# Chunk state tables of a hybrid pooling and state-space block, built from on-chip column tables on GpSimd and transposed by TensorE, in place of two broadcast loads per group quad

## The chip, the cores and the metric

One Trainium2 chip, eight cores, one program on all of them. Each core computes the whole recurrence over all tokens for the states it needs and the output of its own 128 of the 1024 latent tokens; there is no traffic between the cores. The metric is the device time in microseconds of the slowest core. TensorE (PE) multiplies, PEld is its weight load, VectorE is DVE, ScalarE is ACT, GpSimd is POOL, and SyncE is SP, which here only issues DMAs.

## The reference

One layer: an adaLN-modulated RMSNorm, one combined input projection, two mixers in parallel (centred box means on the latent grid, and a bidirectional diagonal complex state-space mixer in 64 groups of 16 channels with 64 states each), a SiLU gate, one output projection, a gated residual and a final RMSNorm. The part that the change touches is the input side of the state-space mixer:

```
lam = lax.complex(lam_re, lam_im)
dt = jnp.exp(log_dt)[:, None]
a_bar = jnp.exp(lam * dt)
b_bar = ((a_bar - 1.0) / lam)[..., None] * b
bu = lax.complex(einsum('blgh,gnh->blgn', ug, b_bar.real),
                 einsum('blgh,gnh->blgn', ug, b_bar.imag))
_, hs = lax.associative_scan(_linear_combine, (a, bu), reverse=reverse, axis=1)
y = einsum('blgn,ghn->blgh', hs.real, c_re) - einsum('blgn,ghn->blgh', hs.imag, c_im)
```

It is done for both directions, over 256 context and 1024 latent tokens, in float32.

## The kernel before

The recurrence is done in chunks of L = 8 tokens. For each of the 64 groups, the state that one chunk adds is a product of the chunk's 8 x 16 inputs (X, 128 rows) with a table E of 128 x 128 per real and imaginary part: row (t, h) of E holds the input weight of channel h times the power of the decay that is left at the chunk's end for token t; its columns are the 64 states of both directions. Groups are taken four at a time, a **quad**; there are 16 quads (q = 0 to 15), and four quads make a batch. All engines walk over the quads in program order, each with its own waits.

**TensorE**, quad q: `states(q)` multiplies X by E (line 624) into PSUM banks 0 to 3. Then come the main fill units of the quad (weight tiles of the gate path "z", line 561, of the adaLN gate, line 549, of the pooling path, line 573), between them in the second and third quad of a batch two parts of the `readout` of the batch before (lines 655 to 657). Then `strips(q)` (line 639) multiplies the readout table F by the input columns BZ. After it one trailing fill unit runs, and then states(q+1). Quads 4 and 8 have four main units, quad 12 has three, quads 10, 13 and 15 have none, quad 14 has a set of transposes, and the others have one or two.

**GpSimd**, quad q: it builds E(q) from two tables that were loaded broadcast over the partitions (PT, the powers, line 380; BT, the input weights, line 383), lines 1474 to 1478. Then it builds BZ(q), the input weight columns, from bq (lines 1486 to 1491). After quads 2, 6, 10 and 14 it also builds rotation tables (`turns`).

**ScalarE**, quad q: it evicts the strips (line 813), lays the 8 tap rows of Mt by 8 DMAs (`lay_taps`, line 824; in the first quad of a batch after the first, this is put off into the next quad), and then issues the loads for quad q+2: bq (line 763), cq (768) and X (776).

**VectorE**, quad q: `slots(q)` reads the four PSUM banks of states(q) and frees them, then the F table of quad q+1, and at the ends of batches a scan.

**SyncE** issues in one queue the PT and BT loads of quad q+2 (1 MB together) and then the weight tiles of the fill units, 1 MB each in two halves, into a ring of two.

The powers in PT come from an early step: VectorE multiplies powers pw and input factors kap into pk, TensorE turns pk in four rounds (line 445), VectorE copies the result to pT, and GpSimd stores it to the scratch p_scr.

Of the kernel before, what the change touches and what calls it, by code (L numbers as in the profile page):

```python
# [24 lines left out]
L = 8  # L25
# [6 lines left out]
GQ = 4  # L32
# [18 lines left out]
def hybrid_block(nc, a, out):  # L51
# [6 lines left out]
    with es:  # L58
# [6 lines left out]
        p_scr = scratch("p_scr", [NQ, L, 2, GQ, 128])  # L65
# [64 lines left out]
        pT = [in_row(4 + i)(f"pT{i}", [SG, L // 2, 2, 128]) for i in range(2)]  # L130
# [7 lines left out]
        pk = in_row(10)("pk", [128, L, 2, SG])  # L138
# [43 lines left out]
        PT = p3("PT", [128, 2, 2, GQ, 128])  # L182
        BT = p3("BT", [128, 2, 2, GQ, 128])
        TG = p3("TG", [128, 2, 2, GQ * 64])
# [103 lines left out]
        def _(sp):  # L288
# [86 lines left out]
            def load_tables(q):  # L375
                s = q % 2
                if q >= 2:

                    sp.wait_ge(sm("e_ready"), q - 1)
                sp.dma_start(PT[:, s, :, :, :].rearrange("p ri g n -> p (ri g n)"),  # L380
                             p_scr[q].rearrange("t ri g n -> t (ri g n)").unsqueeze(1).broadcast_to([L, SH, 2 * GQ * 128])) \
                    .then_inc(sm(f"pt_loaded{s}"), 16)
                sp.dma_start(BT[:, s, :, :, :].rearrange("p ri g n -> p (ri g n)"),
                             a["b_rows"][q].rearrange("h ri g n -> h (ri g n)").unsqueeze(0).broadcast_to([L, SH, 2 * GQ * 128])) \
                    .then_inc(sm(f"bt_loaded{s}"), 16)


            sp.wait_ge(sm("w_used"), W_TILES - 2)
            sp.wait_ge(sm("h_own_ready"), 1)
            sp.wait_ge(sm("p_stored"), 16 * 2 * GQ)  # L390
            for q in range(2):
                load_tables(q)
                unit_load(q)
# [33 lines left out]
        def _(pe):  # L427
# [9 lines left out]
            def turn_tables():  # L437

                pe.wait_ge(sm("ident_ready"), 2)
                pe.wait_ge(sm("pk_ready"), 1)  # L440
                for r in range(4):
                    if r >= 2:
                        pe.wait_ge(sm("pT_evicted"), r - 1)
                    for i in range(4):
                        mm = pe.transpose(ps[0:SG, 5 + r % 2, 128 * i:128 * (i + 1)], pk[:, 2 * r + i // 2, i % 2, :], ident[:, :])
                    mm.then_inc(sm("pT_done"), 1)

            def spread_rms():

# [34 lines left out]
            for b in range(4):  # L484
                for k in range(KT):
# [127 lines left out]

            def states(q):
                s = q % XRING
                pe.wait_ge(sm(f"x_quad{q % XRING}"), 16 * (q // XRING + 1))
                pe.wait_ge(sm("e_ready"), q + 1)
# [4 lines left out]
                for g in range(GQ):  # L622
                    for ri in range(2):
                        mm = pe.matmul(ps[:, g, NC * ri:NC * (ri + 1)], E[:, q % 2, g, ri, :], X[:, s, g, :], start=True, stop=True)  # L624
# [35 lines left out]

            for q in range(NQ):

                states(q)

# [44 lines left out]
        def _(act):  # L709
# [92 lines left out]

            def z_out(c, units):
# [91 lines left out]
        def _(dve):  # L895
# [109 lines left out]
            kr, ki = (kap[:, i:i + 1, :].unsqueeze(1).broadcast_to([128, L, 2, SG]) for i in range(2))  # L1005
            for rows, way in ((slice(0, 64), slice(L - 1, None, -1)), (slice(64, 128), slice(0, L))):
                src = pw[rows, way, :, :]
                TT(ptmp[0][rows, :, :, :], src, kr[rows], ALU.mult)
                link(TT(ptmp[1][rows, :, :, :], src, ki[rows], ALU.mult))
            link(TT(pk[:, :, 0, :], ptmp[0][:, :, 0, :], ptmp[1][:, :, 1, :], ALU.subtract))  # L1010
            TT(pk[:, :, 1, :], ptmp[0][:, :, 1, :], ptmp[1][:, :, 0, :], ALU.add).then_inc(sm("pk_ready"), 1)
            for r in range(4):
                dve.wait_ge(sm("pT_done"), r + 1)
                dve.tensor_copy(pT[r // 2][:, 2 * (r % 2):2 * (r % 2) + 2, :, :].rearrange("p t ri n -> p (t ri n)"), ps[0:SG, 5 + r % 2, :]) \
                    .then_inc(sm("pT_evicted"), 1)


# [43 lines left out]
            for b in range(4):  # L1061
# [3 lines left out]
                if b == 1:  # L1065
                    dve.wait_ge(sm("p_stored"), 16 * 2 * GQ)
# [136 lines left out]

            def gate_row_out():
# [38 lines left out]
            def slots(q):  # L1243

                dve.wait_ge(sm("s_done"), q + 1)
                src = ps[:, 0:GQ, 0:2 * NC].rearrange("p g (s c) -> p g s c", c=OC)
                t0, t1 = (TV[:, i, :].rearrange("p (g s c) -> p g s c", g=GQ, c=OC) for i in range(2))
                wr, wi = (WT[:, GQ * q:GQ * (q + 1), i, :].unsqueeze(2).broadcast_to([128, GQ, 2 * NSLOT, OC]) for i in range(2))
                TT(t0, src, wr, ALU.mult)  # L1249
                TT(t1, src, wi, ALU.mult)  # L1250

                g0 = GQ * (q % QB)
                for rows, way in ((slice(0, 64), slice(None)), (slice(64, 128), slice(None, None, -1))):
                    own = ps[rows, 0:GQ, 0:2 * NC].rearrange("p g (ri c) -> p g ri c", ri=2)[:, :, :, NC - OC:NC]
                    e = dve.tensor_copy(Sown[rows, g0:g0 + GQ, :, :], own[:, :, :, way])
# [106 lines left out]
        def _(gp):  # L1362
# [101 lines left out]
            for q in range(NQ):  # L1464
                s = q % 2
                gp.wait_ge(sm(f"pt_loaded{s}"), 16 * (q // 2 + 1))
                gp.wait_ge(sm(f"bt_loaded{s}"), 16 * (q // 2 + 1))
                if q >= 2:
                    gp.wait_ge(sm("s_done"), q - 1)
                for h in range(2):  # L1470
                    gs = slice(2 * h, 2 * h + 2)
                    t0, t1 = (TG[:, i, :, :] for i in range(2))
                    bt, pt = (x[:, s, :, gs, :].rearrange("p ri g n -> p ri (g n)") for x in (BT, PT))
                    TT(t0, bt, pt[:, 0:1, :].broadcast_to([128, 2, GQ * 64]), ALU.mult)  # L1474
                    link(TT(t1, bt, pt[:, 1:2, :].broadcast_to([128, 2, GQ * 64]), ALU.mult))  # L1475
                    tr = [t_.rearrange("p ri (g n) -> p ri g n", g=2) for t_ in (t0, t1)]
# [100 lines left out]
```

## Time and profile before

| | |
|---|---|
| runs (us) | 930.24, 928.91, 925.49; median 928.91 |
| the profiled execution: span of the slowest core | 929.4 us |
| spans of the eight cores | 909.0 to 929.4 us |
| mean granted TensorE clock of the slowest core | 0.836 of 2.4 GHz |
| busy share of the span: PE, PEld, DVE, ACT, POOL | 72%, 48%, 61%, 14%, 33% |
| moved by DMA | 173.25 MB, mean 186 GB/s |

The span runs from the first to the last instruction of a core; the profiled span of 929.4 us lies 0.5 us above the median of the three runs. The program has three long stages: the modulation and the input projection of the state-space channels (to about 430 us), the 16 quads (about 431 to 796 us), and the end, with the output projection (to 929 us). A wait is idle time of an engine in front of an instruction, put down to what came last.

### The profile page before, as it was taken

To read this page: it belongs to the slowest core of one execution; us is meant where nothing else is said; L and a number is where in the kernel's file an instruction comes from. 1 tells how busy PE (TensorE), PEld (TensorE's weight loads), DVE (VectorE), ACT (ScalarE), POOL (GpSimd) and SP (SyncE) were. 2 spreads that over 40 slices of the span, in tenths; PEclk is the share of its full clock that TensorE was granted. 3 is DMA by queue.
4 is the path that set the end of the run, shared out by engine and by line. 5 is a ranking of instruction groups with operands and counts; after the bars stand their busy time and mean duration, and the time that the engine had idled before them with its cause. 6 is when DMAs were issued, how large, how long until landed. Compare 5 with 4: busy or idle time off the path is not lost.

```text
span 929.4 us, 10285 instructions; the slowest of 8 cores (909.0 to 929.4 us)
## 1 busy us (share of the span) xinstructions
PE 671.8 (72%) x3872; PEld 443.6 (48%) x3872; DVE 565.7 (61%) x923; ACT 127.9 (14%) x223; POOL 305.7 (33%) x438
## 2 busy tenths in 40 slices
PE   1566986678797879795145668965856596898995
PEld 0022554457676758684022326632545485483442
DVE  4636584615798998941654596479849886800014
ACT  2603120312211101100000000110001011101011
POOL 0010001000245544446554475463744594100000
PEclk9975998698898999897677777877868788878998
DMA  8979767650512123168789878978988954765991
GB/s 246 328 223 270 240 201 241 221 191 23 133 55 85 46 75 91 50 130 242 161 189 217 230 221 219 194 229 216 280 222 201 222 185 111 226 202 172 286 336 45
DMA packets 93707, 173.25 MB, mean 186 GB/s; under 512 B 26709, under 2 KB 54357, under 8 KB 93145
## 3 DMA queue, kind: packets, MB, share of 16 engines
q1 hardware_dynamic: 59178, 151.03, 57.3%
q10 hardware_dynamic: 32000, 12.07, 6.2%
q0 software_dynamic: 2480, 9.50, 2.8%
q8 instruction: 30, 0.49, 0.2%
q14 instruction: 19, 0.16, 0.1%
HBM read 155.20 MB, written 13.17 MB: 181 GB/s over the span
## 4 chain that ended last, share of the span: by engine, by line
PE 37%; DMA 31%; DVE 23%; SPq 4%; issue 3%; ACT 1%; POOL 1%; ACTq 1%; DVEq 0%; POOLq 0%
DMA w<-in_w_z 7%; DMA w<-in_ada_gate 6%; DMA ada_buf<-in_ada_mod 5%; PE ps L611 5%; PE ps L561 4%; DMA X<-u_scr 4%; PE ps L624 4%; DMA x_in<-in_xT 3%; PE ps L601 3%; PE ps L458 3%; DVE v_run L1116 3%; PE ps L459 3%; PE ps L460 3%; DVE pad L1126 2%; DVE v_run L1121 2%
## 5 line engine op out<-in xcount | busy, mean ns | idle before, releaser
L458 PE MATMUL ps<-h,w_hi 128*128 128x512 f32 (+1 forms) x384 | 147.8, 385 | 44.7 <-DVE w_lo L1057 30.2
L459 PE MATMUL ps<-h,w_hi 128*128 128x512 f32 (+1 forms) x384 | 144.6, 377 | 0.0
L460 PE MATMUL ps<-h,w_lo 128*128 128x512 f32 (+1 forms) x384 | 143.4, 374 | 0.0
L561 PE MATMUL ps<-w,h_own 128*128 128x512 f32 x128 | 75.2, 737 | 57.0 <-DMA w<-in_w_z 56.9
L458 PEld LDWEIGHTS ps<-h,w_hi 128*128 128x128 f32 x384 | 78.2, 204 | 65.5 <-issue 25.0
L459 PEld LDWEIGHTS ps<-h,w_hi 128*128 128x128 f32 x384 | 78.2, 204 | 11.6
L460 PEld LDWEIGHTS ps<-h,w_lo 128*128 128x128 f32 x384 | 77.4, 202 | 12.6
L1474 POOL TENSOR_TENSOR TG<-BT,PT 128x512 f32<-128x512 f32 x32 | 43.3, 1354 | 100.2 <-DMA BT<-in_b_rows 97.8
L561 PEld LDWEIGHTS ps<-w,h_own 128*128 128x128 f32 x128 | 29.0, 240 | 96.9 <-DMA w<-in_w_z 63.2
L624 PE MATMUL ps<-X,E 128*128 128x160 f32 x256 | 48.0, 352 | 37.1 <-DMA X<-u_scr 18.6
L624 PEld LDWEIGHTS ps<-X,E 128*128 128x128 f32 x256 | 45.5, 233 | 47.7 <-issue 27.7
L491 PE MATMUL ps<-ada_buf,cs 128*2 128x256 f32 x512 | 41.9, 451 | 27.3 <-DMA ada_buf<-in_ada_mod 14.7
L1249 DVE TENSOR_TENSOR TV<-ps,WT 128x1280 f32<-128x1280 f32 x16 | 23.8, 1490 | 56.5 <-PE ps L624 56.1
L813 ACT ACTIVATE strip<-ps 16x240 f32<-16x240 f32 x64 | 23.1, 362 | 226.1 <-PE ps L639 195.9
L611 PE MATMUL ps<-w,brT 128*128 128x512 f32 x96 | 47.7, 658 | 3.3 <-DMA w<-in_out_w 3.3
L549 PE MATMUL ps<-w,cs 128*1 128x512 f32 x128 | 27.4, 696 | 30.4 <-DMA w<-in_ada_gate 30.4
L1259 DVE TENSOR_REDUCE sred<-TV 128x80 f32<-128x1280 f32 x32 | 46.1, 1480 | 2.3
L1475 POOL TENSOR_TENSOR TG<-BT,PT 128x512 f32<-128x512 f32 x32 | 47.0, 1468 | 0.0
L731 ACT ACTIVATE w_hi<-w_raw 128x512 fp32r<-128x512 f32 (+1 forms) x32 | 21.7, 682 | 164.4 <-PE ps L460 144.4
L1057 DVE TENSOR_TENSOR w_lo<-w_raw,w_hi 128x512 fp32r<-128x512 f32 (+1 forms) x32 | 27.5, 861 | 23.5 <-ACT w_hi L731 22.1
L433 PE MATMUL ps<-sq,ones 128*32 128x320 f32 x128 | 19.5, 741 | 28.7 <-ACT sq L717 28.7
L573 PE MATMUL ps<-w,dif 128*128 128x256 f32 x128 | 33.7, 424 | 8.2 <-DMA w<-in_w_pool 8.2
(243 smaller groups left out, 1150.1 us busy)
## 6 DMA issues: line engine op xcount, KB each, us to landing
ada_buf<-in_ada_mod SPq DMA_DIRECT2D x64, 512.0 KB, 6.9
w<-in_w_z SPq DMA_DIRECT2D x32, 512.0 KB, 8.4
w<-in_ada_gate SPq DMA_DIRECT2D x32, 512.0 KB, 13.1
w<-in_out_w SPq DMA_DIRECT2D x32, 512.0 KB, 13.1
x_in<-in_xT SPq DMA_DIRECT2D x8, 1280.0 KB, 19.4
PT<-p_scr SPq DMA_DIRECT2D x16, 512.0 KB
BT<-in_b_rows SPq DMA_DIRECT2D x16, 512.0 KB
w<-in_w_pool SPq DMA_DIRECT2D x16, 512.0 KB, 11.6
```

The lines of the kernel that those rows point to most:

```text
L458: pe.matmul(dst, wh, ah, start=start, stop=False, skip_group_check=True)
L459: pe.matmul(dst, wh, al, start=False, stop=False, skip_group_check=True)
L460: return pe.matmul(dst, wl, ah, start=False, stop=stop, skip_group_check=True)
L491: mm = pe.matmul(ps[32 * q:32 * q + 2, 7, ADA], cs[:, k, :], ada_buf[n % 4][:, q, :], start=k == 0, stop=k == KT - 1)
L561: mm = pe.matmul(ps[:, 7, :], h_own[k // 8][:, k % 8, :], w[:, NB * kk:NB * (kk + 1)], start=k == 0, stop=k == KT - 1)
L573: mm = pe.matmul(ps[:, 6 + pool_group(i) // 2, PGW * (i % 2):PGW * (i % 2 + 1)], dif[i % 2][:, k, :], w[:, PGW * kk:PGW * (kk + 1)], start ...
L601: mm = pe.matmul(ps[:, 4 + n, :], yT[:, i, :], w[:, NB * n:NB * (n + 1)], start=False, stop=i == 7)
L611: mm = pe.matmul(ps[:, n, :], brT[:, i, :], w[:, NB * n:NB * (n + 1)], start=i == 0, stop=False)
L624: mm = pe.matmul(ps[:, g, NC * ri:NC * (ri + 1)], E[:, q % 2, g, ri, :], X[:, s, g, :], start=True, stop=True)
L1259: e = dve.tensor_reduce(sred[:, i, :, :].rearrange("p g s -> p (g s)"), t.rearrange("p g s c -> p (g s) c"), AX.X, ALU.add)
L1474: TT(t0, bt, pt[:, 0:1, :].broadcast_to([128, 2, GQ * 64]), ALU.mult)
L1475: link(TT(t1, bt, pt[:, 1:2, :].broadcast_to([128, 2, GQ * 64]), ALU.mult))
```

## The change

E is no longer built from broadcast rows. GpSimd builds it transposed (ET, states on the partitions) from tables that have the states on the partitions already: BZ(q), which it has just built for the strips, and pwe, a copy of the powers in the order of the chunk's tokens. TensorE then turns ET by 4 transposes per half quad into PSUM bank 3, and ScalarE evicts each half to E. Bank 3 is freed for this by putting the fourth group of `states` into the unused columns of banks 0 and 1, so that VectorE reads it in separate instructions. The loads of PT and BT, the scratch p_scr and the early steps that filled it (pk, the four rounds of transposes, pT, its stores) are gone. The order of loads on ScalarE's queue is as before.

```
@@ sync
-                if q + 2 < NQ:
-                    load_tables(q + 2)
@@ tensor
+            def turn_chunk_table(q, half):
+                pe.wait_ge(sm("et_ready"), q + 1)
+                if q > 0 or half > 0:
+                    pe.wait_ge(sm("e_turned_out"), 2 * q + half)
+                for i in range(4):
+                    mm = pe.transpose(ps[:, 3, 128 * i:128 * (i + 1)], ET[:, q % 2, 2 * half + i // 2, i % 2, :], ident[:, :])
+                mm.then_inc(sm("e_turned"), 1)
...
             for q in range(NQ):
 
                 states(q)
+                if q + 1 < NQ:
+                    turn_chunk_table(q + 1, 0)
...
+                if q + 1 < NQ:
+                    turn_chunk_table(q + 1, 1)
                 strips(q)
@@ scalar
+                if q + 1 < NQ:
+                    chunk_table_out(q + 1, 0)
                 units_out(FILL_BEFORE[q], STRIP_AT[q])
...
+                if q + 1 < NQ:
+                    chunk_table_out(q + 1, 1)
                 strip_evict(q)
@@ vector
+            dve.tensor_copy(pwe[0:64, :, :, :], pw[0:64, L - 1::-1, :, :])
+            dve.tensor_copy(pwe[64:128, :, :, :], pw[64:128, 0:L, :, :]).then_inc(sm("pwe_ready"), 1)
@@ gpsimd
             for q in range(NQ):
                 s = q % 2
-                gp.wait_ge(sm(f"pt_loaded{s}"), 16 * (q // 2 + 1))
-                gp.wait_ge(sm(f"bt_loaded{s}"), 16 * (q // 2 + 1))
-                if q >= 2:
-                    gp.wait_ge(sm("s_done"), q - 1)
-                for h in range(2):
...
                 gp.wait_ge(sm(f"b_quad{s}"), 16 * (q // 2 + 1))
...
+                if q >= 2:
+                    gp.wait_ge(sm("e_turned"), 2 * (q - 1))
+                TT(t0, kb(0), pb(0), ALU.mult)
+                link(TT(t1, kb(1), pb(1), ALU.mult))
+                link(TT(et(0), t0, t1, ALU.subtract))
+                TT(t0, kb(0), pb(1), ALU.mult)
+                link(TT(t1, kb(1), pb(0), ALU.mult))
+                link(TT(et(1), t0, t1, ALU.add))
+                gp.sem_inc(sm("et_ready"), 1)
```

The order of GpSimd's instructions for quad 2, before. The semaphores that an instruction waits for stand in brackets; b_quad0 is the load of bq, pt_loaded0 and bt_loaded0 those of PT and BT:

```order
156 L1474 TENSOR_TENSOR TG<-BT,PT 128x512 [waits gp_chain,s_done,bt_loaded0,pt_loaded0]
157 L1475 TENSOR_TENSOR TG<-BT,PT 128x512
158 L1477 TENSOR_TENSOR E<-TG 128x2x128 [waits gp_chain]
159 L1478 TENSOR_TENSOR E<-TG 128x2x128
160 L1474 TENSOR_TENSOR TG<-BT,PT 128x512 [waits gp_chain]
161 L1475 TENSOR_TENSOR TG<-BT,PT 128x512
162 L1477 TENSOR_TENSOR E<-TG 128x2x128 [waits gp_chain]
163 L1478 TENSOR_TENSOR E<-TG 128x2x128
164 L1486 TENSOR_TENSOR tb<-bq,kap 128x128 [waits gp_chain,strip_done,b_quad0]
```

The same place of the changed kernel:

```order
149 L1452 TENSOR_TENSOR tb<-bq,kap 128x128 [waits gp_chain,strip_done,b_quad0]
150 L1453 TENSOR_TENSOR tb<-bq,kap 128x128
151 L1454 TENSOR_TENSOR BZ<-tb 128x4x16 [waits gp_chain]
152 L1455 TENSOR_TENSOR BZ<-tb 128x4x16
153 L1456 COPY BZ<-BZ 64x8x16 [waits gp_chain]
154 L1457 COPY BZ<-BZ 64x8x16
155 L1475 TENSOR_TENSOR TG<-BZ,pwe 128x512 [waits gp_chain,e_turned]
156 L1476 TENSOR_TENSOR TG<-BZ,pwe 128x512
157 L1477 TENSOR_TENSOR ET<-TG 128x4x128 [waits gp_chain]
158 L1478 TENSOR_TENSOR TG<-BZ,pwe 128x512 [waits gp_chain]
159 L1479 TENSOR_TENSOR TG<-BZ,pwe 128x512
160 L1480 TENSOR_TENSOR ET<-TG 128x4x128 [waits gp_chain]
```

The table's eight instructions stood ahead of the wait for bq and the strips; its six new ones stand behind BZ.

TensorE between strips(1) and strips(2) in the changed kernel, where gate unit, states(2), then the half of quad 3's table, and the units z and gate follow (before, the same rows without those of ET):

```order
1371 L516 MATMUL ps<-w_1_148,cs 1x512 [waits half_loaded1]
1372 L516 MATMUL ps<-w_1_148,cs 1x512
1373 L516 MATMUL ps<-w_1_148,cs 1x512 [waits unit_loaded1]
1374 L516 MATMUL ps<-w_1_148,cs 1x512
1375 L601 MATMUL ps<-X,E 128x160 [waits s_read,e_turned_out,x_quad2]
1376 L601 MATMUL ps<-X,E 128x160 x7
1377 L587 MATMUL ps<-ident,ET 128x128 [waits e_turned_out,et_ready]
1378 L587 MATMUL ps<-ident,ET 128x128 x3
1379 L528 MATMUL ps<-w_0_147,h_own_138 128x512 [waits half_loaded0]
```

So the first wait for quad 3's table, et_ready, now stands behind states(2) and ahead of the main units of quad 2; before, the first wait for it stood at states(3).

ScalarE around strips(1) in the changed kernel; what is issued after the taps is for quad 3 (before, the same rows without the first):

```order
144 L789 ACTIVATE E<-ps 128x512 [waits e_turned]
145 L805 ACTIVATE strip<-ps 16x240 [waits m_loaded0,strip_done]
146 L805 ACTIVATE strip<-ps 16x240 x3
147 L816 DMA Mt<-strip 16x4x128 [waits strip_evicted]
148 L816 DMA Mt<-strip 16x4x128 x7
149 L747 DMA bq<-in_b_cols 128x128 [waits bz_ready]
150 L752 DMA cq<-in_c_cols_q 128x4x32 [waits f_ready]
151 L760 DMA X<-u_scr 128x640
```

The load of bq for quad 3 stands behind the strips and the taps of quad 1, where it stood before.

## Rows read from the trace of the kernel before

**Rows 1.** The page's chain of work that ended last, shares of the span.
```profile
PE 37%; DMA 31%; DVE 23%; SPq 4%; issue 3%; ACT 1%; POOL 1%; ACTq 1%; DVEq 0%; POOLq 0%
```

**Rows 2.** One window: us, busy of the five engines (instructions), clock, DMA share, GB/s.
```profile
445.00:790.00 345.00, 226.59 (x1576) 149.78 (x1576) 242.67 (x311) 30.47 (x71) 189.45 (x282) 0.77 0.82 208
```

**Rows 3.** Waits: engine, tile, line, releaser: total us, times, longest.
```profile
POOL TG L1474 <- DMA BT<-in_b_rows: 97.8, 12, 12.7
POOL tb L1486 <- DMA bq<-in_b_cols: 58.1, 7, 14.7
PE ps L561 <- DMA w<-in_w_z: 56.9, 7, 20.7
```

**Rows 4.** Timeline of PE: start us, us, work, [idle before].
```profile
476.17 1.06 PE L639 MATMUL ps<-F,BZ 128*16 128x112 f32 x48
...
489.86 3.33 PE L549 MATMUL ps<-w,cs 128*1 128x512 f32 x8 [12.64 <-DMA w<-in_ada_gate]
...
540.09 3.60 PE L561 MATMUL ps<-w,h_own 128*128 128x512 f32 x8
543.61 1.04 PE L549 MATMUL ps<-w,cs 128*1 128x512 f32 x8
...
553.15 6.58 PE L561 MATMUL ps<-w,h_own 128*128 128x512 f32 x8 [8.50 <-DMA w<-in_w_z]
...
795.11 1.06 PE L639 MATMUL ps<-F,BZ 128*16 128x112 f32 x48
```

**Rows 5.** Timeline of ACT and of its DMA issues (ACTq) after strips(1) and strips(4).
```profile
477.29 1.48 ACT L813 ACTIVATE strip<-ps 16x240 f32<-16x240 f32 x4 [34.20 <-PE ps L639]
478.81 5.14 ACTq L824 DMA_DIRECT2D Mt<-strip  x8
483.99 0.59 ACTq L763 DMA_DIRECT2D bq<-in_b_cols  x1
...
561.65 0.33 ACTq L763 DMA_DIRECT2D bq<-in_b_cols  x1
```

**Rows 6.** The tile bq, and DMA issues by line: KB each, median us to landing.
```profile
DMA to landing us min/median/max: 5.4/10.9/24.4
...
u_scr<-ust SPq DMA_DIRECT2D x56, 80.0 KB, 2.4
...
BT<-in_b_rows SPq DMA_DIRECT2D x16, 512.0 KB
```

**Rows 7.** Timeline of POOL in one quad, and two of its groups (busy, mean ns).
```profile
461.03 1.26 POOL L1474 TENSOR_TENSOR TG<-BT,PT 128x512 f32<-128x512 f32 x1 [10.86 <-DMA BT<-in_b_rows]
...
468.32 0.73 POOL L1478 TENSOR_TENSOR E<-TG 128x256 f32<-128x256 f32 x1
469.30 0.40 POOL L1486 TENSOR_TENSOR tb<-bq,kap 128x128 f32<-128x128 f32 x1 [0.24 <-POOL E L1478]
...
471.12 0.29 POOL L1491 COPY BZ<-BZ 64x128 f32<-64x128 f32 x1
...
L1474 POOL TENSOR_TENSOR TG<-BT,PT 128x512 f32<-128x512 f32 x32 | 43.3, 1354 | 100.2 <-DMA BT<-in_b_rows 97.8
...
L1475 POOL TENSOR_TENSOR TG<-BT,PT 128x512 f32<-128x512 f32 x32 | 47.0, 1468 | 0.0
```

**Rows 8.** Timeline of PE: first and last row of a readout pair; eight transposes; the pool mix.
```profile
754.61 0.29 PE L655 MATMUL ps<-X,Mt 128*128 128x16 f32 x2
...
759.67 0.37 PE L657 MATMUL ps<-H,F 128*128 128x16 f32 x2
...
768.30 1.04 PE L528 MATMUL ps<-ident,pds 128*128 128x128 f32 x8
...
776.69 5.76 PE L585 MATMUL ps<-pool_wt,pdT 128*128 128x256 f32 x16
```

**Rows 9.** The first quad: PE, and ACT's issue of bq for quad 2.
```profile
440.50 1.05 PE L639 MATMUL ps<-F,BZ 128*16 128x112 f32 x48
...
450.01 0.59 ACTq L763 DMA_DIRECT2D bq<-in_b_cols  x1
```

**Rows 10.** PE in the first stage, where the reciprocal norms are spread.
```profile
71.71 1.45 PE L452 MATMUL ps<-nrm_r,ones 1*128 1x320 f32 x8 [5.14 <-DVEq L1022]
```

More of the change, by code:

```diff
@@ L181, in hybrid_block @@
         E = p3("E", [128, 2, GQ, 2, 128])
-        PT = p3("PT", [128, 2, 2, GQ, 128])
-        BT = p3("BT", [128, 2, 2, GQ, 128])
-        TG = p3("TG", [128, 2, 2, GQ * 64])
+        ET = p3("ET", [128, 2, GQ, 2, 128])
+        pwe = p3("pwe", [128, L, 2, SG])
+        TG = p3("TG", [128, 2, GQ, L, SH])
         tb = p3("tb", [128, 2, GQ, 2, SH])
@@ L373, in unit_load @@
                     sp.dma_start(fg_bc[:, :], a["final_g"].to_broadcast([128, D])).then_inc(sm("end_loaded"), 16)
[L375 to L385 removed]
             sp.wait_ge(sm("w_used"), W_TILES - 2)
             sp.wait_ge(sm("h_own_ready"), 1)
[L390 to L393, printed above, removed]
+            for u in range(2):
+                unit_load(u)
             sp.wait_ge(sm("w_used"), W_TILES - 1)
@@ L435, in _, with spread_rms @@
                 mm.then_inc(sm("ss_done"), 1)
-            def turn_tables():
+            def spread_rms():
                 pe.wait_ge(sm("ident_ready"), 2)
[L440 to L448, printed above, removed]
                 pe.wait_ge(sm("rstd_ready"), 1)
@@ L623, in states @@
                     for ri in range(2):
-                        mm = pe.matmul(ps[:, g, NC * ri:NC * (ri + 1)], E[:, q % 2, g, ri, :], X[:, s, g, :], start=True, stop=True)
+                        bank, c0 = (g, NC * ri) if g < GQ - 1 else (ri, 2 * NC)
+                        mm = pe.matmul(ps[:, bank, c0:c0 + NC], E[:, q % 2, g, ri, :], X[:, s, g, :], start=True, stop=True)
                 mm.then_inc(sm("s_done"), 1)
@@ L659, in readout @@
                         mm.then_inc(sm("quad_read"), 1)
+            pe.wait_ge(sm("u_evicted"), NM - 1)
+            for half in range(2):
+                turn_chunk_table(0, half)
             for q in range(NQ):
                 states(q)
+                if q + 1 < NQ:
+                    turn_chunk_table(q + 1, 0)
                 parts = {1: [0, 1], 2: [2, 3]}.get(q % QB, []) if q > QB else []
@@ L800, in _, with chunk_table_out @@
             u_evict(NM - 1)
+            def chunk_table_out(q, half):
+                act.wait_ge(sm("e_turned"), 2 * q + half + 1)
+                act.activation(E[:, q % 2, 2 * half:2 * half + 2, :, :].rearrange("p g ri n -> p (g ri n)"), ps[:, 3, :], ACT.Copy) \
+                    .then_inc(sm("e_turned_out"), 1)
+            for half in range(2):
+                chunk_table_out(0, half)
             def z_out(c, units):
@@ L1003, in _ @@
             powers(pw, L, ptmp)
[L1005 to L1015, printed above, removed]
             v, r, t = (nrm[n][:, :] for n in ("v", "r", "t"))
@@ L1492, in _, with kb, pb, et @@
                 gp.sem_inc(sm("bz_ready"), 1)
+                if q == 0:
+                    gp.wait_ge(sm("pwe_ready"), 1)
+                if q >= 2:
+                    gp.wait_ge(sm("e_turned"), 2 * (q - 1))
+                t0, t1 = (TG[:, i, :, :, :] for i in range(2))
+                def kb(ri):
+                    return BZ[:, s, :, ri, 2 * SH:].unsqueeze(2).broadcast_to([128, GQ, L, SH])
+                def pb(ri):
+                    return pwe[:, :, ri, GQ * q:GQ * (q + 1)].rearrange("p t g -> p g t").unsqueeze(3).broadcast_to([128, GQ, L, SH])
+                def et(ri):
+                    return ET[:, s, :, ri, :].rearrange("p g (t h) -> p g t h", t=L)
+                TT(t0, kb(0), pb(0), ALU.mult)
[5 more added lines that the diff above has]
+                gp.sem_inc(sm("et_ready"), 1)
                 if q % QB == 2:
```

41 lines of the change are left out of this document (11 added, 30 removed).

## The prediction

> **What bounds the kernel now.** I read the page's chain first. Over the whole span it is shared between TensorE, DMA and VectorE [rows 1], so no engine alone is the bound. The stage that the change works in is the quads, and there the windows tell more: in 345 us TensorE is busy for 227, VectorE for 243, GpSimd for 189, while the 16 DMA engines are busy for 82% of the time at 208 GB/s [rows 2]. The waits say the same from the other side: TensorE waits for weight tiles of the fill units, GpSimd waits 97.8 us in all for the broadcast tables, and 58.1 us for the small load of bq [rows 3]. The reader is to see a stage that is bound by its transfers. From the end of strips(1), 476.17 + 1.06 = 477.2 us, to the end of strips(15), 795.11 + 1.06 = 796.2 us [rows 4], it takes 319 us for 14 quads, 22.8 us each.
>
> The view that decides here is the timeline of ScalarE's queue. After strips(1) it evicts, issues eight taps in 5.14 us, and only then issues the load of bq for quad 3, at 483.99 [rows 5]: 6.8 us after the strips ended. After strips(4), which have no taps behind them, it issues it at once (561.65). Nobody feels this now: BZ(q+2), which needs bq, is used only by strips(q+2), more than a quad later, and E does not need it at all.
>
> **The change, part by part.**
>
> *Removed traffic.* 16 pairs of 512 KB each [rows 6], 16.8 MB, of which 14 pairs (14.7 MB) fall into the quads. At 208 GB/s that is 70 us of the DMA engines' time. It is a gain only if nothing else takes the place of the transfers.
>
> *The new order.* ET(q) is built from BZ(q), BZ(q) from bq(q), and bq(q) is loaded behind strips(q-2). TensorE's first half of the turn of quad q stands right behind states(q-1), ahead of the main units and strips of quad q-1. So a loop closes: strips(q-2), eviction, taps, load of bq(q), BZ(q), ET(q), turn(q), main units, strips(q-1). In the old order, TensorE could go on to strips(q-1) without any of it. Behind the waiting transposes are queued the units, the readout and the strips, and behind the strips ScalarE's taps and next bq. Only one unit and states(q-1) run beside this chain. I therefore price each quad as chain plus TensorE's work behind the turn.
>
> *The chain.* From the strips' end to the issue of bq: 6.8 us with taps, 0.1 without [rows 5]. Landing: it was 5.4 us at least and 10.9 in the median; the 80 KB stores of u, at a quiet queue, took 2.4 [rows 6]. I take 4.5 behind taps and 5.5 without (these fall into the reload of two weight tiles), between the 2.4 and the 10.9 and near the minimum of bq itself, as the tables ahead of it in the DMA engines are gone. BZ: 469.30 to 471.41, 2.1 us, and 0.3 to the next instruction. ET: six instructions of 512 elements where four of 512 and four of 256 took 461.03 to 469.05, 8.0 us [rows 7]. At 1.26 us each they take 7.6, with gaps 7.9. The operands are repeated in other dimensions than before, which no row shows for 512 elements; below I take the same 1.26, above the 1.47 of the dearer group. VectorE builds its tables at the same time, so I use the mean of the two groups, 1.41 us [rows 7]: 8.5, with gaps 8.9. Sum: 6.8 + 4.5 + 2.1 + 0.3 + 8.9 = 22.6 us with taps, 0.1 + 5.5 + 11.3 = 16.9 without.
>
> The Trainium skill (DMA: Bandwidth & Descriptors, section "Anatomy of one DMA") gives a DMA a fixed cost of about 2.0 us, whatever its size, measured for GpSimd's path. By it a 64 KB load would land in about 2.15 us, an estimate from that page, and the sum below would be 34 us less, 1037 us. The landing rows of bq, never under 5.4 us, speak for a queue, so I don't take it.
>
> *Behind the turn, every quad:* two halves of the turn at 0.5 us (eight transposes took 1.04 [rows 8]), strips 1.05, 0.5 for semaphores, and 2.4 us because TensorE starts after a long idle time at half its clock: a gate unit then took 3.33 us and 1.04 when warm [rows 4], a difference of 2.3. That makes 5.0.
>
> *Units:* z 3.6, gate 1.04 [rows 4], a pool unit taken as a z unit. Quads 2, 3, 7, 9 have z and gate (4.65), 4 and 8 twice that, 5 and 6 a gate, 11 one pool unit, 12 three, 14 the transposes: 18.6 + 18.6 + 2.1 + 3.6 + 10.9 + 1.05 = 54.9. Readout pairs in six quads: 754.61 to 760.0, 5.4 us [rows 8], up to 7.4 cold; I take 6, so 36. The ring holds two tiles, so the third unit of quads 4, 8 and 12 waits for its load: 8.5 us at 553.15 [rows 4] behind 3 MB, now behind less: 5.5, 5.5 and 4, so 15.
>
> *Sum of quads 2 to 14:* ten chains with taps 226, three without 50.7 (quads 5, 9, 13), 13 x 5.0 = 65, units 54.9, readouts 36, ring 15: 447.6 us, 34.4 per quad. Quad 15 has no further table: pool mix 5.8 [rows 8], states and strips, 10 us with a cold start. Together 457.6 against 319: **+139**.
>
> *The entry.* strips(0) ended at 441.5, and bq(2) was issued at 450.0 [rows 9], 8.5 us later. ET(0) is covered by the last projection tile. ET(1), behind BZ(0), ET(0) and BZ(1), takes until about 441, so strips(0) ends at about 449.5; then 8.5 + 4.5 + 11.3 + 5.0 + 4.65 gives 483.5 for the end of strips(1) against 477.2: **+6**.
>
> *The first stage.* TensorE's four rounds of transposes and the wait of 5.14 us for the norms behind VectorE's copies of pT go [rows 10]. The stream of modulation weights sets the pace there, so of the 5.1 I count **-3**; between 0 and 5.
>
> *At no cost:* VectorE's split reads (one instruction becomes two, twice, and two copies become four) lie in an engine that is busy 243 of 345 us, and now idle for longer; without that cover about 0.5 us per quad. ScalarE's two evictions per quad, not more than the 1.48 us of a strip eviction each [rows 5], lie behind units or readouts; where these are missing they add at most 1. The copies to pwe lie under the last projection tile. The end from strips(15) on is unchanged.
>
> 929.4 + 139 + 6 - 3 = 1071. The profile's span is its own time, 0.5 us from the median of the runs, so I say **1070 us**.
>
> **The rivals.**
>
> *The relief wins (faster).* If the tables came in time, the stage would lose up to 70 us, to about 860, or 870 with the DVE-bound parts left in; the loads of weights now in the chain [rows 1, 3] speak for it. The Trainium skill (DMA: Bandwidth & Descriptors, "Issuing engines are not separate DMA queues") says that all DMAs share the same 16 engines and interleave, so that every other load, bq too, profits. Against it: at 22.6 us the chain alone is as long as a whole quad is now. It decides when the loop is under 22.8 us, that is, the chain at 22.6 - 11.6 = 11 us or less. BZ and ET alone take 10.0 uncontended [rows 7], and the issue behind the taps 6.8. Chance 0.07.
>
> *No change:* the loss in the loop equals the relief, a chain of 11 to 12 us. Chance 0.03.
>
> *The landing stays slow.* If bq still lands in 10.9 us [rows 6], because the taps in front of it in the same queue and not the broadcast tables made it late, the loop grows by 10 x 6.4 + 3 x 5.4 = 80 us: 1151. The waits for bq, 7 of up to 14.7 us [rows 3], speak for it; the smaller traffic against. Chance 0.09.
>
> *A milder loop,* below 1005: landing 2.4, ET at 7.9 and no waits for the ring give -30 - 13 - 15, and a warm clock up to -31: 982. Chance 0.06.
>
> **How the numbers follow.** The loop with my terms has 0.75, between 1005 and 1125: landing between 2.4 and 8 us, ET between 7.9 and 10, the cold start halved or whole. Range 1000 to 1130: it leaves out the fast rivals, half of the mild case and most of the slow landing. Under 0.5% is about what a measurement of this kernel cannot tell from no change. Faster 0.07, same 0.03, slower 0.90.
>
> **What would show it.** After: PE's longest waits name GpSimd's ET (or its queue) ahead of the transposes, some 13 times 10 to 18 us; GpSimd's wait for bq is the only large one it has; waits for z and gate tiles nearly vanish; DMA falls to about 140 GB/s in the quads, the granted clock falls, strips are 34 us apart, 5 us less where the quad before had no taps. ET's instructions take 1.26 to 1.5 us. I am wrong if the strips stand 20 us apart and GpSimd's tables are ready before TensorE asks; if bq lands within 3 us (then nearer 1040); or if the strided operands of ET cost more (each 0.1 us per instruction is 8 us in all).

## The result, and the profile after

Times are medians in microseconds; the ratio is to the kernel before, run on the same chip in turn, with its 95% interval. Disturbed executions are left out of the ratios: two rows have none, as most of theirs were disturbed, and that of e3b stands on few. The last column is read from TensorE's timeline in each profile: the end of strips(1) to the end of strips(15), 14 quads.

| kernel | time | ratio | strips(1) to strips(15) |
|---|---|---|---|
| before | 929.58 | | 319.0 |
| **after** | **1077.18** | **1.1605 [1.1573, 1.1636]** | 460.5 |
| e1_early | 997.69 | 1.0659 [1.0556, 1.0762] | 374.6 |
| e2_bq4 | 929.46 | 0.9941 [0.9886, 0.9996] | 319.6 |
| e3_bq4_bz4 | 870.17 | 0.9313 [0.9189, 0.9436] | 267.3 |
| e5_notab | 862.54 | 0.9212 [0.9097, 0.9327] | 260.7 |
| e4_half | 1059.02 | 1.1323 [1.1242, 1.1404] | 430.8 |
| e6_late | 972.84 (before there 941.7) | none | 354.3 |
| e3b_bq4_bz4 | 884.94 | 0.9446 [0.9357, 0.9534] | 269.4 |
| e7_own | 886.28 | 0.9433 [0.9350, 0.9516] | 268.2 |
| e9_half_load | 1135.27 | 1.2155 [1.2050, 1.2260] | 510.1 |
| e10_before_bq4 | 938.71 | 0.9941 [0.9881, 1.0001] | 311.4 |
| e11_after | 1086.76 (before there 937.34) | none | 469.0 |

The change makes the kernel 16% slower. The predicted time was 1070 (1000 to 1130), with 0.90 for slower. The profiled span is 1075.2 us on the slowest core. I read the profile in the order in which I had read that of before. First the page's chain, by engine and by line:

```profile
PE 37%; DMA 18%; DVE 16%; POOL 15%; ACTq 6%; issue 3%; ACT 2%; SPq 1%; DVEq 0%; POOLq 0%
DMA bq<-in_b_cols 7%; ACTq L816 6%; DMA ada_buf<-in_ada_mod 4%; PE ps L578 4%; PE ps L528 4%; PE ps L428 3%; PE ps L429 3%; PE ps L430 3%; PE ps L568 3%; DMA x_in<-in_xT 3%; PE ps L587 2%; DVE v_run L1097 2%; POOL ET L1477 2%; PE ps L634 2%
```

Against [rows 1], DMA fell from 31% to 18%, but GpSimd went from 1% to 15% and ScalarE's DMA issues from 1% to 6%. The first two entries by line are a 64 KB load and the issue of the taps (L816, before L824). Neither is big work; a chain consists of what is waited for.

The window over the quads (us, busy of PE, PEld, DVE, ACT, POOL, granted clock, DMA share, GB/s), to hold against [rows 2]:

```profile
445.00:930.00 485.00, 258.52 (x1706) 180.99 (x1706) 250.46 (x367) 46.59 (x98) 177.39 (x252) 0.70 0.41 117
```

VectorE and GpSimd are busy for about as many microseconds as before (250 and 177 against 243 and 189), and TensorE for 31 more (258 against 227), with the transposes and a lower clock, in 485 us instead of 345. The DMA share halved, from 0.82 to 0.41, at 117 GB/s, where the prediction had about 140. So no engine has 140 us more to do; all of them wait. The waits say for what (engine, tile, line, releaser: total us, times, longest):

```profile
POOL tb L1452 <- DMA bq<-in_b_cols: 293.0, 15, 28.2
PE ps L587 <- POOLq L1481: 222.7, 16, 20.4
DVE TV L1235 <- PE ps L601: 185.5, 15, 31.8
```

GpSimd waits for bq, TensorE for GpSimd's ET, VectorE for TensorE's states. Of the waits in [rows 3], the one for broadcast tables is gone, and that for z tiles fell from 56.9 to 12.1 us, as this group shows (busy, mean ns | idle before):

```profile
L528 PE MATMUL ps<-w,h_own 128*128 128x512 f32 x128 | 72.1, 710 | 12.1 <-DMA w<-in_w_z 12.1
```

One turn of the loop, from the timeline of all engines after strips(1), where [rows 5] showed the same place before (start us, us, work, [idle before]):

```profile
476.31 1.06 PE L616 MATMUL ps<-F,BZ 128*16 128x112 f32 x48
...
478.95 6.04 ACTq L816 DMA_DIRECT2D Mt<-strip  x8
...
485.03 0.59 ACTq L747 DMA_DIRECT2D bq<-in_b_cols  x1
...
487.87 0.40 POOL L1452 TENSOR_TENSOR tb<-bq,kap 128x128 f32<-128x128 f32 x1 [10.07 <-DMA bq<-in_b_cols]
...
491.07 1.41 POOL L1475 TENSOR_TENSOR TG<-BZ,pwe 128x512 f32<-128x512 f32 x1 [0.18 <-POOL BZ L1457]
491.56 1.54 DVE L1212 TENSOR_TENSOR TV<-cq,pwq 128x576 f32<-128x576 f32 x1
...
498.49 1.26 POOL L1480 TENSOR_TENSOR ET<-TG 128x512 f32<-128x512 f32 x1
...
499.86 1.12 PE L587 MATMUL ps<-ident,ET 128*128 128x128 f32 x4 [19.25 <-POOLq L1481]
...
507.69 1.06 PE L616 MATMUL ps<-F,BZ 128*16 128x112 f32 x48
```

Strips(1) end at 477.4. bq is issued 7.7 us later, lands 2.8 us after that, and BZ and ET take until 499.75, another 11.9 us: 22.4 us in all. TensorE has stood for 19.25 of them, and reaches strips(2) at 507.69, 31.4 us after strips(1). Behind quad 4, which has no taps, the issue follows at once and the landing is the long piece:

```profile
582.91 0.36 ACT L805 ACTIVATE strip<-ps 16x240 f32<-16x240 f32 x1 [0.42 <-PE ps L616]
582.92 0.33 ACTq L747 DMA_DIRECT2D bq<-in_b_cols  x1
...
591.61 0.40 POOL L1452 TENSOR_TENSOR tb<-bq,kap 128x128 f32<-128x128 f32 x1 [28.24 <-DMA bq<-in_b_cols]
...
599.70 1.88 POOL L1480 TENSOR_TENSOR ET<-TG 128x512 f32<-128x512 f32 x1
...
601.69 1.12 PE L587 MATMUL ps<-ident,ET 128*128 128x128 f32 x4 [11.20 <-POOLq L1481]
```

The landing of all 16 loads of bq, to hold against the first line of [rows 6] (10.9 in the median):

```profile
DMA to landing us min/median/max: 1.9/4.3/15.6
```

### The profile page after: what moved, and what is told of

The parts are those of the page before. It is cut to its first block, busy times and chain, and to the rows that moved or that the text cites. A ratio compares the mean times of both kernels' runs of the same rounds, so it can differ in the third digit from the quotient of the medians.

```text
span 1075.2 us, 10540 instructions; the slowest of 8 cores (1052.5 to 1075.2 us)
## 1 busy us (share of the span) xinstructions
PE 711.9 (66%) x3984; PEld 477.7 (44%) x3984; DVE 571.8 (53%) x979; ACT 146.8 (14%) x255; POOL 291.7 (27%) x398
## 4 chain that ended last, share of the span: by engine, by line
PE 37%; DMA 18%; DVE 16%; POOL 15%; ACTq 6%; issue 3%; ACT 2%; SPq 1%; DVEq 0%; POOLq 0%
DMA bq<-in_b_cols 7%; ACTq L816 6%; DMA ada_buf<-in_ada_mod 4%; PE ps L578 4%; PE ps L528 4%; PE ps L428 3%; PE ps L429 3%; PE ps L430 3%; PE ps L568 3%; DMA x_in<-in_xT 3%; PE ps L587 2%; DVE v_run L1097 2%; POOL ET L1477 2%; PE ps L634 2%; PE ps L633 2%
## 5 line engine op out<-in xcount | busy, mean ns | idle before, releaser
L587 PE MATMUL ps<-ident,ET 128*128 128x128 f32 x128 | 30.2, 380 | 223.5 <-POOLq L1481 222.7
L428 PE MATMUL ps<-h,w_hi 128*128 128x512 f32 (+1 forms) x384 | 149.1, 388 | 43.5 <-DVE w_lo L1040 29.2
L429 PE MATMUL ps<-h,w_hi 128*128 128x512 f32 (+1 forms) x384 | 146.4, 381 | 0.0
L1235 DVE TENSOR_TENSOR TV<-ps,WT 128x960 f32<-128x960 f32 x32 | 36.8, 1151 | 185.5 <-PE ps L601 185.5
L587 PEld LDWEIGHTS ps<-ident,ET 128*128 128x128 f32 x128 | 21.1, 199 | 233.0 <-POOLq L1481 212.8
L1452 POOL TENSOR_TENSOR tb<-bq,kap 128x128 f32<-128x128 f32 x16 | 6.9, 434 | 293.2 <-DMA bq<-in_b_cols 293.0
L429 PEld LDWEIGHTS ps<-h,w_hi 128*128 128x128 f32 x384 | 79.0, 206 | 11.6
L528 PE MATMUL ps<-w,h_own 128*128 128x512 f32 x128 | 72.1, 710 | 12.1 <-DMA w<-in_w_z 12.1
L789 ACT ACTIVATE E<-ps 128x512 f32<-128x512 f32 x32 | 19.1, 597 | 400.6 <-PE ps L587 395.9
L461 PE MATMUL ps<-ada_buf,cs 128*2 128x256 f32 x512 | 45.0, 471 | 27.0 <-DMA ada_buf<-in_ada_mod 19.5
L601 PEld LDWEIGHTS ps<-X,E 128*128 128x128 f32 x256 | 38.1, 199 | 8.9 <-issue 8.6
L601 PE MATMUL ps<-X,E 128*128 128x160 f32 x256 | 40.0, 312 | 1.9 <-issue 1.9
```

Of the source, the lines that this page charges most:

```text
L428: pe.matmul(dst, wh, ah, start=start, stop=False, skip_group_check=True)
L429: pe.matmul(dst, wh, al, start=False, stop=False, skip_group_check=True)
L461: mm = pe.matmul(ps[32 * q:32 * q + 2, 7, ADA], cs[:, k, :], ada_buf[n % 4][:, q, :], start=k == 0, stop=k == KT - 1)
L528: mm = pe.matmul(ps[:, 7, :], h_own[k // 8][:, k % 8, :], w[:, NB * kk:NB * (kk + 1)], start=k == 0, stop=k == KT - 1)
L587: mm = pe.transpose(ps[:, 3, 128 * i:128 * (i + 1)], ET[:, q % 2, 2 * half + i // 2, i % 2, :], ident[:, :])
L601: mm = pe.matmul(ps[:, bank, c0:c0 + NC], E[:, q % 2, g, ri, :], X[:, s, g, :], start=True, stop=True)
```

## The experiments

**e1_early** moves one load in the changed kernel: bq for quad q+2 is issued right behind the strip evictions, ahead of the taps.

```
@@ scalar
+                if q + 2 < NQ:
+                    load_b(q + 2)
                 (lay_taps)
-                    load_b(q + 2)
```

> The changed kernel with one edit: ScalarE issues the load of bq for quad q+2 right behind the strips' eviction, ahead of the eight taps. The order theory (the loop strips, taps, load of bq, BZ, ET, turn is what costs): the ten quads with taps save their 6.8 us of issue but the load now meets the reload of two weight tiles, as it does after quads without taps, where it took 8.7 us to land in the changed kernel against about 4.3: 10 x (6.8 - 4.4) = 24 us less, about 1050 us, between 1010 and 1060. The rival, that the new work on GpSimd and TensorE is the cost, expects 1077 again.

Ratio 1.0659: 88 us are gone (0.0946 of 930), far more than the 24 that I had expected, and 997.69 lies below the range that I gave. The timeline after strips(1):

```profile
472.90 1.06 PE L616 MATMUL ps<-F,BZ 128*16 128x112 f32 x48
...
474.04 0.34 ACTq L747 DMA_DIRECT2D bq<-in_b_cols  x1
...
475.54 6.10 ACTq L816 DMA_DIRECT2D Mt<-strip  x8
...
479.83 0.40 POOL L1453 TENSOR_TENSOR tb<-bq,kap 128x128 f32<-128x128 f32 x1 [4.68 <-DMA bq<-in_b_cols]
...
490.21 1.12 PE L587 MATMUL ps<-ident,ET 128*128 128x128 f32 x4 [13.02 <-POOLq L1482]
```

The chain is now 474.0 to 490.2, 16.2 us instead of 22.4. Summed over the 13 tables in each profile, the issue behind the strips fell from 74.6 to 2.4 us, the landing rose from 57.9 to 60.9, BZ and ET together fell from 140.0 to 127.3, and TensorE's part behind ET from 181.1 to 177.0: -86 us, and the column of the table says 460.5 - 374.6 = 86. I had expected the landing to give most of it back. It did so only by 3 us, and an earlier ET met VectorE's tables less often. None of the 13 tables took more than 11.0 us in e1, six took 11.6 to 12.2 in the changed kernel. So each microsecond on the loop counts, once per quad.

**e2_bq4** gives bq a ring of four, loaded four quads ahead; **e3_bq4_bz4** gives BZ one of four too, so that GpSimd need not wait for strips(q-2). Both are edits of the changed kernel.

```
-        bq = p3("bq", [128, 2, GQ, 2, SH])
+        bq = p3("bq", [128, 4, GQ, 2, SH])
@@ scalar
+                if q + 4 < NQ:
+                    load_b(q + 4)
@@ e3 alone
-        BZ = p3("BZ", [128, 2, GQ, 2, 48])
+        BZ = p3("BZ", [128, 4, GQ, 2, 48])
-                if q >= 2:
-                    gp.wait_ge(sm("strip_done"), q - 1)
+                if q >= 4:
+                    gp.wait_ge(sm("strip_done"), q - 3)
```

> The changed kernel with a ring of four for bq instead of two, and its loads issued four quads ahead instead of two. BZ keeps its two slots, so ET(q) still waits for strips(q-2). The order theory: issue and landing leave the chain (10 x 11.1 + 3 x 8.8 = 137 us), BZ and ET stay in it: about 940 us, 925 to 960. The rival, new work is the cost: 1060 to 1077. If TensorE's stalls behind states fall to 3 to 6 us each, the order theory holds.

> As the run before, and BZ also has four slots, so that GpSimd builds BZ and ET of the next quads without a wait for the strips of two quads ago. The order theory: nothing of the loop is left, and the relief of 16.8 MB shows at last: 860 to 900 us, faster than the original kernel. The rival, that the new work is the cost, expects at least 1000. A third view, that the transfers removed were hidden anyway, expects 920 to 935.

e2 stands at 0.9941 [0.9886, 0.9996], at the level of the kernel before. Its waits:

```profile
POOL tb L1455 <- PE ps L616: 146.6, 13, 20.3
...
PE ps L587 <- POOLq L1484: 80.3, 15, 10.0
```

The loop is still closed, now by BZ's buffer (GpSimd waits for the strips themselves), but issue and landing are out of it and what is left is BZ and ET, 10.3 us in the mean: 13 x 10.2 us less than after (issue 5.7 and landing 4.5 in the mean) is 132, and the column fell by 141. e3 opens the loop. TensorE's wait for ET shrinks to 10.7 us in all, and the kernel is faster than both: 0.9313. Its window over the quads:

```profile
445.00:715.00 270.00, 225.39 (x1654) 155.08 (x1653) 252.08 (x354) 45.85 (x97) 165.18 (x228) 0.84 0.73 200
```

The quads take 267 us against 319 in the kernel before, with the granted clock at 0.84 (0.70 with the loop, 0.77 before) and the transfers back at 200 GB/s. No run gives the kernel before a ring of four for BZ too, but its trace leaves little to gain by one: GpSimd's waits in the quads are for the broadcast tables (85.4 us) and for bq (58.1), none for the strips that free BZ.

**e3b_bq4_bz4** is the same kernel as e3 once more, on another chip.

> The kernel with rings of four for bq and BZ again, on the chip of the next run, as its base: 0.92 to 0.94 of the original kernel, about 870 us. In its trace VectorE was busy 252 of 270 us in the quads.

Ratio 0.9446, just above the range expected, with executions from 867.09 to 891.39 us; the intervals of the two overlap from 0.9357 to 0.9436. The gain is put at 5.5 to 7%.

**e5_notab** takes the relief alone: the kernel before, with PT and BT loaded for the first two quads only.

```
@@ sync
-                if q + 2 < NQ:
-                    load_tables(q + 2)
@@ gpsimd
-                gp.wait_ge(sm(f"pt_loaded{s}"), 16 * (q // 2 + 1))
+                gp.wait_ge(sm(f"pt_loaded{s}"), 16)
```

> The original kernel with the broadcast tables loaded for quads 0 and 1 only; the later quads compute with these stale tables, so the state-space part of the output is not the reference's. All instructions of the engines stay. It is the relief by itself, without the new order: 14.7 MB less in the quads at 208 GB/s is up to 70 us, so 860 to 880 if the stage is bound by transfers; 925 to 932 if the tables were hidden.

Ratio 0.9212, 73 us of 930. The transfers that the change takes away are worth about what the prediction's 70 us said. How much of that is the DMA engines' time and how much GpSimd's waits for the tables (97.8 us in [rows 3]) or the higher clock (0.84 against 0.77), this run does not separate. The window shows the stage nearly as in e3:

```profile
445.00:715.00 270.00, 217.83 (x1582) 148.83 (x1581) 256.62 (x311) 30.33 (x71) 192.63 (x279) 0.84 0.71 202
```

So e3 keeps most of the relief, 6.9 of 7.9 hundredths by its own ratio and 5.5 by that of its repeat. The closed loop costs 1.1605 - 0.9313 = 0.229, or 213 us, against the same change with the loop open (201 by the repeat).

**e10_before_bq4** is the control: the ring of four for bq in the kernel before.

```
-        bq = p3("bq", [128, 2, GQ, 2, SH])
+        bq = p3("bq", [128, 4, GQ, 2, SH])
+                if q + 4 < NQ:
+                    load_b(q + 4)
```

> A control: the original kernel with the ring of four for bq and its loads four quads ahead. There the strips alone need bq, a quad later, so the order theory expects no change, 0.99 to 1.01 of the original. A gain of several per cent would mean that the late load of bq was a cost of its own in both kernels.

Ratio 0.9941, with 1 at the edge of the interval. The late bq cost the old order nothing that could be told; it is the derived table that makes it costly.

**e4_half** leaves out two of ET's six instructions in the changed kernel.

```
-                TT(t0, kb(0), pb(1), ALU.mult)
-                link(TT(t1, kb(1), pb(0), ALU.mult))
```

> The changed kernel with two of GpSimd's six table instructions left out (the two products of the imaginary half; its sum is taken over the products of the real half, so the imaginary part of the tables, and with it the output, is not the reference's). Two instructions of about 1.35 us leave the chain of 14 quads. The order theory, in which every microsecond of the chain counts once per quad: 14 x 2.8 = 39 us less, 1030 to 1050. If GpSimd's work lies beside the wait for bq or other work: 1070 to 1080.

Ratio 1.1323, 0.028 or 26 us less, two thirds of what was expected. In the quads the full amount is there: against e11, the changed kernel at the same granted clock in the quads (0.66), BZ and ET fell from 140.4 to 105.6 us, and the column from 469.0 to 430.8. Outside the quads e4's profile is 22 us longer than e11's (479.8 + 154.0 against 471.8 + 140.4), at a granted clock of 0.77 ahead of them and 0.73 behind them, against 0.83 and 0.82. The edit adds nothing there; why the clock was lower on that chip is open, and with it where the other 12 us went.

**e6_late** keeps the tables and loads as they are and puts both halves of the turn behind the trailing unit, directly ahead of the next states.

```
-                if q + 1 < NQ:
-                    turn_chunk_table(q + 1, 1)
                 strips(q)
                 (trailing unit)
+                if q + 1 < NQ:
+                    turn_chunk_table(q + 1, 0)
+                    turn_chunk_table(q + 1, 1)
```

> The changed kernel with both halves of the turn of quad q+1 moved on TensorE from between states(q), the units and strips(q) to the end of quad q, right ahead of states(q+1), with ScalarE's evictions moved behind its loads for quad q+2. The load of bq, BZ and ET stay where they are. The order theory: strips(q) no longer wait for the table of quad q+1, so the chain of 22 us runs beside the units and strips of one quad more; what is left is about 22.6 + 2 less the 14 to 20 us of TensorE's work for a quad: 23 to 27 us per quad, 930 to 980 us. The rival, that the work itself costs: 1060 or more.

972.84 against 941.7, with executions from 947.99 to 978.85 us. The chain now passes beside one more quad's units and strips. TensorE's waits show what comes in its place:

```profile
PE ps L587 <- ACT E L788: 65.9, 16, 8.0
...
PE ps L587 <- POOLq L1479: 12.1, 1, 12.1
```

ET is late only once, but the second half of the turn has to wait in each quad until ScalarE has evicted the first out of bank 3, and that eviction now stands behind the taps and the loads in ScalarE's order. One stall is exchanged for another on the next queue.

**e7_own** moves the two halves' copies to Sown, in e3, from VectorE to ScalarE, to try whether VectorE (252 of 270 us busy in e3) is what bounds that kernel.

```
@@ vector
-                    dve.tensor_copy(Sown[rows, g0:g0 + GQ - 1, :, :], own[:, :, :, way])
@@ scalar
+                    act.activation(Sown[rows, g0:g0 + GQ - 1, :, :], own[:, :, :, way], ACT.Copy)
```

> As the run before (rings of four for bq and BZ), with the four copies of a core's own chunk states out of PSUM moved from VectorE to ScalarE, behind VectorE's products (so they never read a bank at the same time). If VectorE is the bound of the quads once the tables are out of the way, its four copies of 0.25 us and a gap go from 14 to 16 quads: 12 to 18 us less than the run before, about 855. If TensorE or the transfers bound it, no difference, or 1 to 3 us more from the longer handover to states.

```profile
445.00:715.00 270.00, 239.19 (x1614) 162.07 (x1614) 224.92 (x292) 51.97 (x148) 171.92 (x233) 0.77 0.73 204
```

The same window of e3b, on the same chip and at nearly the same granted clock:

```profile
445.00:715.00 270.00, 238.67 (x1607) 162.24 (x1608) 249.63 (x350) 44.75 (x95) 175.71 (x242) 0.78 0.74 207
```

VectorE is busy for 225 us instead of 250, and neither the column (268.2 against 269.4) nor the ratio (0.9433 against 0.9446) moves; TensorE has no wait for ScalarE's copies in the quads. It holds at a higher clock too: the two cores of e7 that had 0.85 and 0.87 in the quads took 257 us for them, the two of e3b that had 0.85 and 0.88 took 253 and 258. So VectorE alone is not the bound. It isn't far from it either: in e3, at 0.84, five of its lines still hold 36% of the chain through the quads. TensorE, busy for 239 of 270 us at 0.77, or the transfers at 204 GB/s remain; which of them it is stays open.

**e9_half_load** puts transfers back and nothing else: in the changed kernel SyncE loads one 512 KB broadcast table per quad into a tile that nobody reads. **e11_after** is the changed kernel again, on the same chip.

```
+                sp.dma_start(dump[:, :], a["b_rows"][q].rearrange("h ri g n -> h (ri g n)").unsqueeze(0).broadcast_to([L, SH, 2 * GQ * 128])) \
+                    .then_inc(sm("dumped"), 16)
```

> The changed kernel with one of the two removed broadcast loads of 512 KB per quad put back, into a tile that nobody reads. The order theory: the chain sets the time of a quad and the transfers lie beside it, so 8.4 MB more (40 us of the DMA engines at 208 GB/s) cost little: the landing of bq may be 0 to 1 us later, 0 to 14 us in all, about 1.16 to 1.18 of the original kernel. If the relief of the traffic is felt in the changed kernel, it loses its half: 30 to 40 us, about 1.20.

> The changed kernel once more, as the base of the two runs before on the same chip: 1.15 to 1.17 of the original.

e11 took 1086.76 against 937.34, 1.16 of it, as expected. e9 is beyond what I had expected, 1.2155 of the kernel before. Its profiled span is 1132.7 us against 1081.1 in e11: 41 us more in the column and 11 ahead of strips(1). The landing of bq in e9 and in e11:

```profile
DMA to landing us min/median/max: 5.2/8.1/15.0
```

```profile
DMA to landing us min/median/max: 2.1/4.6/13.7
```

Summed over the 13 tables, the landing went from 58.6 to 99.4 us, which is the whole of the difference between the columns (510.1 - 469.0 = 41). The added loads are 8.4 MB in all, and e9's window (445 to 930 us) still shows the DMA engines busy for 0.46 of the time only; the stage isn't short of transfers. But bq is in the loop, and it shares the engines with whatever is under way. This is what the Trainium skill says (DMA: Bandwidth & Descriptors, "Issuing engines are not separate DMA queues"): DMAs of all issuers run on the same 16 engines and interleave. The runs agree: SyncE's load delays one that ScalarE issues by 3.5 us in the median.

## Why the prediction came out as it did

The 13 tables of quads 3 to 15, summed by the prediction's own terms; the measured sums are read from the timeline (ends of strips, issues of bq, first instruction on bq, last of ET).

| term, quads 2 to 15 | predicted | measured |
|---|---|---|
| strips' end to issue of bq, ten with taps, three without | 68.3 | 74.6 |
| landing | 61.5 | 57.9 |
| BZ, gap and ET | 146.9 | 140.0 |
| behind the turn, seven quads without readout | 97.1 | 88.1 |
| behind the turn, six quads with readout | 73.9 | 93.0 |
| quad 15 | 10 | 6.9 |
| sum | 457.6 | 460.5 |

**The loop: right.** The mechanism, the place of the wait and its engines are those forecast, 16 waits for GpSimd's table ahead of the transposes, up to 20.4 us. The chain after strips(1) is 22.4 us, forecast 22.6. e1, e2 and e3 take the links out one after another, and the time falls with each.

**Issue.** 7.4 us with taps instead of 6.8. Five of the ten took 6.7 or 6.8, as forecast, and three 7.1 to 7.7, as after strips(1), where the eight taps took 6.04 us against 5.14 in [rows 5]. The other two come from the order of ScalarE's work: 8.5 behind strips(9), whose evictions waited for the taps put off from quad 8, and 9.7 behind strips(13), where ScalarE first waited for the trailing unit, to evict it.

**Landing: the sum right, its parts not.** With taps it was 3.7 us in the mean (4.5 forecast), without 7.1 (5.5): 8.7, 5.3 and 7.2. The median was 4.3 us and the shortest 1.9. The Trainium skill (DMA: Bandwidth & Descriptors, "Anatomy of one DMA") has a fixed cost of about 2.0 us, whatever the size; the trace agrees with that for the shortest landing alone. Thirteen loads at 2.15 us, an estimate by that page, would be 28 us where 57.9 were measured.

**BZ and ET.** The mean of 1.41 us for an instruction was a mean over two cases. Where VectorE's products for F meet little or nothing of them, GpSimd needs 9.4 to 10.3 us for BZ and ET together (seven tables); where VectorE builds F at the same time, 11.6 to 12.2 (six tables).

**Behind the turn: two errors that nearly cancel.** The six readouts were put at 6 us each, and the quads with them cost 19 us more in all. Five of the six took 10.3 or 10.4 us, at a granted clock of 0.50, and that of quad 9 8.0 in its two parts. In quad 5:

```profile
604.55 0.61 PE L632 MATMUL ps<-X,Mt 128*128 128x16 f32 x2
...
614.39 0.59 PE L634 MATMUL ps<-H,F 128*128 128x16 f32 x2
614.81 1.09 PE L587 MATMUL ps<-ident,ET 128*128 128x128 f32 x4
```

That is 10.3 us for the pair of parts, and 5.4 in [rows 8]. I had put a cold one at 7.4 at most. Against it, the ring of weight tiles held TensorE less than I had taken: 4.3 us in quad 4, 3.5 in quad 8 and 1.6 in quad 12, 9.3 where 15 was forecast, and the quads without a readout came out 9 us cheaper in all. That the two errors cancel is luck.

**The entry: a step that failed.** +6 was forecast for the end of strips(1), and it came at 477.4, where it had been 477.2 before: +0. ET(1) was ready at 440.2, as forecast (441). But strips(0) ended at 447.0, not 449.5; bq went out 6.9 us later, not 8.5, and BZ and ET took 9.4 us, as VectorE's products for F met them for 1.3 us only, and not 11.3.

**The first stage: another.** The norms are spread 5.3 us earlier, at 66.42 us, against 71.71 in [rows 10]. That is more than the -3 I took:

```profile
66.42 1.45 PE L422 MATMUL ps<-nrm_r,ones 1*128 1x320 f32 x8
```

But the forecast also had ET(0) covered by the last projection tile, and it was not. TensorE's first work behind the projection, after and before:

```profile
430.88 1.08 PE L587 MATMUL ps<-ident,ET 128*128 128x128 f32 x4 [13.64 <-POOLq L1481]
```

```profile
431.72 4.56 PE L624 MATMUL ps<-X,E 128*128 128x160 f32 x16 [9.75 <-POOLq L1479]
```

The projection ends at 417.2 instead of 422.0, and 3.9 of these 4.7 us go into a longer wait for the first table. The two halves of the turn and their evictions follow, so that states(0) starts at 434.56, 2.8 us later than before. Nothing of the -3 reached the quads, and the two steps together gave 0 where +3 was forecast.

**The end.** Forecast unchanged, it took 1075.2 - 937.9 = 137.3 us, and 929.4 - 796.2 = 133.2 before: 4 us more, spread over the stage and not followed further.

```profile
936.83 1.06 PE L616 MATMUL ps<-F,BZ 128*16 128x112 f32 x48
```

With the quads at 460.5 - 319.0 = +141.5, the start at 0 and the end at +4, the span is 146 us longer.

**The rivals.** Relief wins: the relief was there (e5), and behind an open loop it wins (e3). I had put the break-even at a chain of 11 us; e2, with a chain of 10.3 us, stands at the old time, which fits. Landing stays slow: it did not, and e9 shows both why (with fewer transfers bq lands sooner) and what it would have cost. e5 agrees: the kernel before without the tables' loads, with the taps still ahead of bq in the queue, has a median landing of 5.8 us where [rows 6] has 10.9. The prediction gave the taps ahead of bq in the same queue as the reason for a slow landing; behind taps it was the shorter one.

## What to carry to other kernels

When a table comes to be computed from another that was loaded late because nobody needed it early, trace the new dependence back to the transfer: if that transfer is triggered by the engine that will wait for the table, it is a loop, and its length per turn, not anyone's busy share, sets the pace. Open the loop first, by buffers and an earlier load (here rings of four instead of two, 4 KB per partition, turned 1.16 into 0.93 to 0.94), and only then count the saved traffic as a gain. Inside such a loop small things have their full price: eight DMA issues (6 us), a 64 KB load, and instructions of two engines that slow each other (up to 2.8 us per table).

## What the runs showed of the hardware

- A 64 KB load lands by what else is under way: median 4.3 and 4.6 us in the changed kernel, 8.1 with one 512 KB load more per quad (e9), 10.9 with 1 MB more [rows 6]. The GB/s alone do not tell it: in e3, at 200 GB/s but without the broadcast loads, the median was 5.9, against 10.9 at 208 GB/s in [rows 2].
- GpSimd and VectorE slow each other. A product of 128x512 elements takes GpSimd 1.10 us alone (e1 and after), and up to 1.72 beside VectorE's products in the tables of quads 3 to 15; the sum that closes ET, 1.26 alone, took 1.88 at 599.70. VectorE's 128x576 product, 0.76 alone, took 1.54 at 491.56 in the rows above. The Trainium skill (SBUF — State Buffer, "Who interferes with whom") says that a VectorE instruction with two inputs in SBUF contends with a GpSimd one that reads SBUF, and that the one that comes second waits. The trace agrees that both get longer; which one came second in each pair was not read. Beside VectorE's reduction and its product that reads PSUM (3.0 and 2.2 us of them during the table of quad 14) GpSimd kept its 1.10 us.
- The stage that waits also runs slower. The granted clock in the quads was 0.70 with the loop, 0.80 in e2's, 0.84 in e3's (0.78 in e3b's, on another chip) and 0.77 in [rows 2], and the readout in quad 5 went at the lower of the two clock levels (1.2 GHz), with a pair of matmuls every 0.43 us. A wait is not the only thing ahead of a fall: the readout behind strips(15) began with a pair every 0.22 us and went on with one every 0.43 from 965.4 us, without idling in between, and in the kernel before the one at 572.7 did the same from 576.1.
- ScalarE can issue a DMA while it evicts: in the fence on quad 4 the load of bq goes out at 582.92, while the strips' evictions ran from 582.91 to 584.4.
